# Modulation vectors of a two-layer trunk: slice products moved from TensorE to VectorE

## The diff under test

Fifteen of the sixteen later groups are no longer multiplied by TensorE. VectorE multiplies each slice by the condition's column, a scalar for each partition, and adds it to one of two 128 x 1024 sums (gather_slice); after the eighth slice TensorE sums each over the partitions with a column of ones (sum_group). The slots for arriving slices go from four to two, the other two hold the sums. Groups of stages 0, 2 and 3: three beside the input loop, two beside the output loop. The second of these is summed within the norm. Group 7 (MOD_CONV) stays as it was, within the convolution's norm. Nothing of the modulation remains beside the GLU loop or in `units_of_input`. The loops with gathers are unrolled in part.

```diff
+MOD_IN = {0: (2, 3, 4), 2: (8, 9, 10), 3: (13, 14, 15)}
+MOD_OUT = {0: (5, 6), 2: (11, 12), 3: (16, 17)}
+MOD_CONV = 7
+IN_SLICES = ((0,), (1, 2), (3, 4), (5, 6), (7,), ())
+OUT_SLICES = (0, 1, 2, 3, 4, 6, 7, 9)
+        mod_raws, mod_sums = mod_raw[:, 0:2], mod_raw[:, 2:4]
...
+            def load_slice(g, k):
+                if g == MOD_CONV and 2 <= k < 4:
+                    sp.wait_ge(mod_summed, gathered_before(g))
+                else:
+                    sp.wait_ge(mod_used, KC * g + k - (3 if g == MOD_CONV and k >= 4 else 1))
+                n = k % 4 if g == MOD_CONV else k % 2
+                src = w_mod[g // 9, k * P:(k + 1) * P, g % 9 * D:(g % 9 + 1) * D]
+                sp.dma_start(mod_raw[:, n], src).then_inc(mod_in[n], 16)
...
+            def gather_slice(g, k):
+                if k:
+                    dve.wait_ge(mod_used, KC * g + k)
+                dve.wait_ge(mod_in[k % 2], slice_there(g, k))
+                for n in range(2):
+                    if k == 0:
+                        last = dve.tensor_scalar(mod_sums[:, n], mod_raws[:, 0], cond[:, 0, n:n + 1], None, ALU.mult)
+                    else:
+                        last = dve.scalar_tensor_tensor(mod_sums[:, n], mod_raws[:, k % 2], cond[:, k, n:n + 1], mod_sums[:, n],
+                                                        ALU.mult, ALU.add)
+                last.then_inc(mod_used, 1)
...
                     # VectorE, input loop
                         for q in range(2):
-                            if q and beside is not None:
-                                copy_mod(mod_in_chunk[s], beside)
+                            if group is not None:
+                                for k in IN_SLICES[half + q]:
+                                    gather_slice(group, k)
+                                if half + q == 5:
+                                    copy_mod(group)
...
                             dve.wait_ge(silu_ready, f0 + 2 * pair + q + 1)
                             dve.tensor_tensor(act_full[:, q], silu_g[:, q], bank[q][:, 0:T], ALU.mult).then_inc(act_ready, 1)
...
                     # VectorE, output loop
                             if q < units:
                                 lower_w(v0 + 12 * i + q + RING, q % RING)
+                            if s in MOD_OUT and q in OUT_SLICES:
+                                gather_slice(MOD_OUT[s][i], OUT_SLICES.index(q))
...
                     # TensorE
+            def sum_group(g0, i=0):
+                pe.wait_ge(mod_copied, i + g0)
+                pe.wait_ge(mod_used, KC * i + KC * (g0 + 1))
+                for n in range(2):
+                    for j in range(4):
+                        mm = pe.matmul(mod_ps[MOD_COLS * j:MOD_COLS * (j + 1), :], sum_w[:, n, :], mod_sums[:, n, MW * j:MW * (j + 1)],
+                                       start=(n == 0), stop=(n == 1))
+                mm.then_inc(mod_summed, 1)
...
-            def variance(norm, beside=()):
+            def variance(norm, conv=False, late=()):
...
-                    if o < BEFORE_NORM and beside:
-                        mod_slice(beside[0], 0, o)
+                    if o < BEFORE_NORM and conv:
+                        mod_slice(MOD_CONV, o)
                     else:
                         keep_warm(1)
+                    if o == 2:
+                        for g in late:
+                            sum_group(g)
...
                     # TensorE, units_of_input
-                    for g in beside:
-                        mod_slice(g, 0, k)
...
                     # TensorE, GLU loop
-                                if i or j >= 2:
-                                    m = 4 * i + j - 2
-                                    mod_slice(mod_glu[0], m // KC, m % KC)
```

More of the change, by code:

```diff
@@ L184, in program @@
             carrier = sb("carrier", [P, 14], F32, region)
-        mod_rows = [square[:, half, 0:MW] for half in range(2)]
+        mod_rows = square[:, 0, 0:MW]
         out_rows = x[:, :, :].rearrange("p o t -> p (o t)").rearrange("p (t c) -> p t c", c=D)
@@ L231, in program @@
         mean_ps, var_ps = bank[4], bank[5]
-        mod_ps = [bank[6][:, half * MW:(half + 1) * MW] for half in range(2)]
-        mod_turned_ps = [bank[7][:, half * 2 * P:(half + 1) * 2 * P] for half in range(2)]
+        mod_ps = bank[6][:, 0:MW]
+        mod_turned_ps = bank[7][:, 0:2 * P]
         def systems_ps(ps):
@@ L258, in program @@
         mod_in = [sem(f"mod_in{n}") for n in range(4)]
-        mod_early_in = [sem(f"mod_early_in{n}") for n in range(KC // 2 + KC)]
+        mod_early_in = [sem(f"mod_early_in{n}") for n in range(KC // 2 + KC - 1)]
+        mod_summed = sem("mod_summed")
         mod_used = sem("mod_used")
@@ L439, in program, with gathered_before, slice_there @@
         ffns = [sum(is_ffn[:s]) for s in range(7)]
[L441 to L456, removed]
+        mod_raws, mod_sums = mod_raw[:, 0:2], mod_raw[:, 2:4]
+        mod_late = {s: MOD_OUT[s][1:] if s in MOD_OUT else () for s in range(stages)}
+        def gathered_before(g):
+            return g - MOD_FIRST - (g > MOD_CONV)
+        def slice_there(g, k):
+            if g == MOD_CONV:
+                return (64 * gathered_before(g) if k % 4 < 2 else 0) + 16 * (k // 4 + 1)
+            return 64 * gathered_before(g) + 32 * (g > MOD_CONV) + 16 * (k // 2 + 1)
         BEFORE_NORM = 4
@@ L487, in ffn_in_units, with load_in_slice, load_out_slices @@
+            def load_in_slice(s, n):
+                load_slice((MOD_IN[s] + MOD_OUT[s])[n // KC], n % KC)
+            def load_out_slices(s, at):
+                for n in range(2 * KC - 2):
+                    if 12 * (n // KC) + OUT_SLICES[n % KC] + 2 * RING == at:
+                        load_slice(MOD_OUT[s][(n + 2) // KC], (n + 2) % KC)
+            def ffn_in_units(s, pair, first=False, which=range(4)):
                 wv = ffn_of(s)[0].rearrange("(k p) m -> p k m", p=P)
-                for j in range(4):
+                for j in which:
@@ L489, in ffn_in_units @@
                     col = (j % 2) * DFF + (j // 2) * P
[L490 to L505, removed]
@@ L507, in load_glu_slice, with ffn_out_unit, after_unit @@
-            def load_glu_slice(m):
-                load_mod(mod_glu[0], m // KC, m % KC)
+                    load_unit(UNIT0[s] + 4 * pair + j, j, wv[:, :, ds(pair * (2 * P) + col, P)], first=first)
+            def ffn_out_unit(s, n):
+                wv = ffn_of(s)[1].rearrange("(k p) m -> p k m", p=P)
+                a, b = FFN_THIRDS[n % 3]
+                load_unit(UNIT0[s] + 2 * FC + n, n % RING, wv[:, a:b, n // 3 * P:(n // 3 + 1) * P], b - a)
+            def after_unit(s, n):
+                if s and s - 1 in MOD_OUT:
+                    load_out_slices(s - 1, 3 * KC + n)
@@ L526, in _ @@
                 if is_ffn[s]:
[L527 to L534, removed]
-                    else:
[L536 to L543, removed]
+                    if s:
+                        for j in range(4):
+                            ffn_in_units(s, 0, which=range(j, j + 1))
+                            after_unit(s, j)
+                    ffn_in_units(s, 1)
+                    if s in MOD_IN:
+                        for n in range(2):
+                            load_in_slice(s, n)
+                        ffn_in_units(s, 2)
+                        for n in range(18):
+                            for k in IN_SLICES[n % 6]:
+                                load_in_slice(s, n // 6 * KC + k + 2)
+                            if n < 16:
+                                ffn_in_units(s, 3 + n // 2, which=range(n % 2 * 2, n % 2 * 2 + 2))
+                            else:
+                                for j in range(2):
+                                    ffn_out_unit(s, n % 2 * 2 + j)
+                    else:
+                        with sp.Fori(2, FC // 2) as i:
                             ffn_in_units(s, i)
@@ L550, in _ @@
                         sp.dma_start(w_ab[:, :, :], dn_w_in[0, :, DN_BLOCKS * P:].rearrange("(k p) m -> p k m", p=P)).then_inc(w_ab_in, 16)
[L551 to L555, removed]
+                    for n in range(RING if s in MOD_IN else 0, 3 * KC):
+                        ffn_out_unit(s, n)
+                        if s in MOD_OUT:
+                            load_out_slices(s, n)
                 elif s == 1:
@@ L567, in _ @@
                         load_first(n)
-                    load_norm_slices(mod_norm_chunk[0], 0)
-                    for n in (4, 5):
+                        after_unit(s, n)
+                    for n in range(RING, 2 * KC):
                         load_first(n)
[L571 to L580, removed]
+                    for n in range(RING):
+                        load_second(n)
                     for k in range(BEFORE_NORM):
-                        load_mod(mod_conv[0], 0, k)
-                    for n in range(4, KC):
+                        load_slice(MOD_CONV, k)
```

(144 more changed lines are left out.)

109 lines of the change are left out of this document (38 added, 71 removed).

## The program it belongs to

```python
m = silu(cond) @ w_mod[l] + b_mod[l]          # [2, 9 * 1024], l = 0, 1
# l = 0: mixer is a convolution module; l = 1: a bidirectional gated DeltaNet
x = LN(alpha * x + 0.5 * m2 * swiglu_ffn(x * (1 + m1) + m0, w_in, w_out))
x = LN(alpha * x +       m5 * mixer(x * (1 + m4) + m3))
x = LN(alpha * x + 0.5 * m8 * swiglu_ffn(x * (1 + m7) + m6, w_in, w_out))

def swiglu_ffn(h, w_in, w_out):               # 1024 -> 2 * 2816, 2816 -> 1024
    a = h @ w_in
    return (silu(a[..., 2816:]) * a[..., :2816]) @ w_out
```

## Where the time went without the edit

| | before |
|---|---|
| median of three runs | 1848.44 us |
| profiled execution, its own time | 1851.65 us |
| its span | 1849.9 us |
| TensorE matmul busy | 1775.9 us (96%) |
| VectorE busy | 974.5 us (53%) |
| ScalarE busy | 794.9 us (43%) |
| GpSimd busy | 303.5 us (16%) |
| granted TensorE clock, mean | 0.992 |
| DMA | 255.35 MB, 138 GB/s |
| TensorE's share of the chain that ended last | 86% (VectorE 5%, DMA 3%) |

### Its profile

One profiled execution on the slowest core, in us unless ns is written; L12 is line 12 of the kernel. 1 busy time (PEld: TensorE's weight loads), 2 busy tenths in 40 slices (PEclk: granted clock), 3 DMA queues, 4 the chain that ended last, 5 costly groups with the idle time before them and its releaser, 6 DMA issues.

```text
span 1849.9 us, 30214 instructions
## 1 busy us (share of the span) xinstructions
PE 1775.9 (96%) x11201; PEld 1651.8 (89%) x11201; DVE 974.5 (53%) x1674; ACT 794.9 (43%) x1305; POOL 303.5 (16%) x293
## 2 busy tenths in 40 slices
PE   5999999999999999999999999999999999999997
PEld 3889999688678999996999997999988877999996
DVE  3434444688765444446434445879455557344444
ACT  1323332578735444325444423655533335444321
POOL 1100000278430000001000002444312131000000
PEclk8999999999999999999999999999999999999999
DMA  9674445575358444455444445433100043444541
GB/s 336 209 237 123 122 137 173 194 228 172 109 170 280 125 120 128 135 173 194 117 133 123 133 126 167 113 103 103 49 15 14 12 129 107 132 122 127 156 121 55
DMA packets 370261, 255.35 MB, mean 138 GB/s; under 512 B 9747, under 2 KB 350339, under 8 KB 370179
## 3 DMA queue, kind: packets, MB, share of 16 engines
q1 hardware_dynamic: 369392, 253.94, 45.4%
q10 hardware_dynamic: 787, 0.32, 0.1%
HBM read 251.60 MB, written 2.62 MB: 137 GB/s over the span
## 4 chain that ended last, share of the span: by engine, by line
PE 86%; DVE 5%; DMA 3%; ACT 2%; issue 1%; POOL 1%; SPq 1%; DVEq 0%; POOLq 0%; ACTq 0%
PE bank L1715 25%; PE bank L1717 24%; PE bank L1716 24%; PE bank L1784 3%; DMA mod_raw<-in_w_mod 3%; PE bank L1943 2%; PE bank L1748 1%; POOL conv L666 1%; SPq L514 1%; PE bank L1955 1%; ACT diag L1038 1%; PE bank L1924 1%; PE bank L1981 1%; PE bank L1993 1%; PE bank L1904 1%
## 5 line engine op out<-in xcount | busy, mean ns | idle before, releaser
L1715 PE MATMUL bank<-h_hi,w_hi 128*128 128x384 f32 x1920 | 654.6, 341 | 6.3 <-POOL h_lo L647 3.0
L1717 PE MATMUL bank<-h_hi,w_lo 128*128 128x384 f32 x1920 | 643.6, 335 | 0.0
L1716 PE MATMUL bank<-h_lo,w_hi 128*128 128x384 f32 x1920 | 643.3, 335 | 0.0
L1110 DVE TENSOR_TENSOR w_lo<-w_raw,w_hi 128x1024 fp32r<-128x1024 f32 x308 | 396.4, 1311 | 192.6 <-ACT w_hi L784 192.4
L784 ACT ACTIVATE w_hi<-w_raw 128x1024 fp32r<-128x1024 f32 x336 | 344.5, 1051 | 317.7 <-PE bank L1717 297.7
L1715 PEld LDWEIGHTS bank<-h_hi,w_hi 128*128 128x128 f32 x1920 | 361.4, 188 | 38.6 <-issue 27.3
L1716 PEld LDWEIGHTS bank<-h_lo,w_hi 128*128 128x128 f32 x1920 | 361.4, 188 | 0.3
L1717 PEld LDWEIGHTS bank<-h_hi,w_lo 128*128 128x128 f32 x1920 | 361.1, 188 | 0.0
L1715 PE MATMUL bank<-act_hi,w_hi 128*128 128x384 f32 x704 | 236.7, 336 | 0.0
L1717 PE MATMUL bank<-act_hi,w_lo 128*128 128x384 f32 x704 | 236.2, 335 | 0.0
L1716 PE MATMUL bank<-act_lo,w_hi 128*128 128x384 f32 x704 | 236.2, 335 | 0.0
(11 more groups left out here) (351 smaller groups left out, 1729.2 us busy)
## 6 DMA issues: line engine op xcount, KB each, us to landing
w_raw<-in_ffn_w_in SPq DMA_DIRECT2D x176, 512.0 KB, 4.7
mod_raw<-in_w_mod SPq DMA_DIRECT2D x132, 512.0 KB, 5.3
w_raw<-in_ffn_w_out SPq DMA_DIRECT2D x64, 448.0 KB, 3.7
w_raw<-in_ffn_w_out SPq DMA_DIRECT2D x32, 512.0 KB, 4.0
w_raw<-in_dn_w_in SPq DMA_DIRECT2D x32, 512.0 KB, 4.0
w_raw<-in_cv_w SPq DMA_DIRECT2D x24, 512.0 KB, 4.1
mod_early<-in_w_mod SPq DMA_DIRECT2D x12, 512.0 KB, 9.7
w_raw<-in_dn_w_out SPq DMA_DIRECT2D x8, 512.0 KB, 4.1
```

Of the source, the lines that this page charges most:

```text
L1110: dve.tensor_tensor(w_lo[:, slot], w_raw[:, slot], w_hi[:, slot].bitcast(F32), ALU.subtract).then_inc(w_lo_ready, 1)
L1715: pe.matmul(ps, w_hi[:, w_slot, k], a_hi, start=start, stop=False)
L1716: pe.matmul(ps, w_hi[:, w_slot, k], a_lo, start=False, stop=False)
L1717: return pe.matmul(ps, w_lo[:, w_slot, k], a_hi, start=False, stop=stop)
```

## A guess before measuring

TensorE was taken to bound the loops where the change acts, busy 96% of the span. Removed work gives 61 us, less 16 for sums and 3 for VectorE's lag: 42 us, so 1806 us, range 1785 to 1830.

## Measured

Faster: a run takes 1.4% less time than it did.

The changed kernel takes 1824.23 us (median of four runs, 1823.23 to 1825.59), against 1850.76 us of the kernel before in the same comparison (four runs, 1847.67 to 1855.61): ratio 0.9855, 95% interval 0.9829 to 0.9880, so 26.5 us or 1.4% faster. The forecast was 1806, range 1785 to 1830. Two of those four runs of the kernel before were long ones (1853.08 and 1855.61): over all its 23 runs in this comparison and the two later ones the median is 1848.09, against which the changed kernel is 23.9 us faster.

What follows compares the result with a forecast made beforehand.

Steps and rivals of the forecast that it cites:

- VectorE can take 290 us more: VectorE in the loops: 120 slices of two passes add 290 us, mostly in idle time; 3 us on the path.
- Behind four norms, 7.5 us each, 30 in all: First units behind four norms: without the interleaved second group, some 7.5 us saved per norm, 30 us in all.
- The slices of stage 0's loop cost 0.77 us each, 18.5 in all: Stage 0's loop: removing 24 slices between weight units from TensorE's path saves 0.77 us each, 18.5 us.
- Each sum costs 1.3 us on TensorE, twelve in loops, 16 us: TensorE in the loops: twelve added sums, twice the records of one slice, cost 1.3 us each, 16 us.
- GLU loop 6 us: GLU loop: of 12.3 us for 16 removed slices, 6 us counted, since VectorE and GpSimd are nearly full there.
- A first group hides behind VectorE's chain and gives nothing: In each norm: the first modulation group hides behind VectorE's own chain, so removing it gives nothing.
- The other side: late slices with two slots, 60 us: Loops: late slices delay low weights, costing TensorE 0.5 us for each of 120 slices; about 1863 us; slower 0.05.

Runs made afterwards that it cites:

- a second profile of nearly the same kernel: The kernel before with one edit: slices 6 and 7 of group 1, at the start, share one semaphore as in the changed kernel; 1848.55 us in one run.

## Afterwards

### Why the prediction was right in direction, and what it mis-sized

The kernel got faster by 26.5 us in the comparison with the forecast (1850.76 to 1824.23, ratio 0.9855), and by 23.9 against the median of all 23 runs of the kernel before (1848.09). **The main cause is that matmuls on modulation slices no longer stand between TensorE's weight matmuls.** With filler matmuls alone put back, without loads, copies or waits, the changed kernel took 1839.89 us (+15.7) when they stood behind the four norms, and 1843.39 us (+19.2) when they stood in the loops of stage 0 and the GLU: 34.9 us together, added up from two kernels. The new sums over the partitions take about 18 us back: three output loops at +2.0 us each, and an input loop at +4.1, in stage 3 seen alone and in stages 0 and 2 inside their smaller totals (3 x 2.0 + 3 x 4.1). The balance: 34.9, and by 0.66 us a slice an estimated 5.3 for the eight slices of stage 2 that were not put back, less 18 for the sums and 1.6 for a longer convolution, is 20.6 of the 23.9, and some 3 us stay open. The profile of the kernel before was of a longer execution (1851.65 us): two norms took 3.9 us more in it than in a second profile of nearly the same kernel, by a lower granted clock in both and a late slice in one.

- *VectorE can take 290 us more, since it falls about 1 us behind in a half with two slices and catches up.* Right. The passes measured 0.75 and 1.28 us (busy +266 us), the halves 9.37 us against TensorE's 8.32. I had allowed 3 us on the path, and none was seen: with half of VectorE's passes over the slices left out the kernel took 1823.15 us and each loop was as long as with all of them, to 0.1 us. The slack of the low weights carried it: in stage 0's loop they were finished 4.2 us or more ahead of TensorE where VectorE gathers nothing, and 1.0 us ahead at the narrowest place where it does.
- *Behind four norms, 7.5 us each, 30 in all.* This step was mis-sized most: 5.0, 5.6, 3.5 and 5.5 us, 19.6 in all, and 15.7 where the stretches of before are taken from executions at full clock. I took nearly the whole wait between the last h_lo (357.1) and the copy (364.48). But without the second group the pair still ends 2.1 us behind the last h_lo (349.69 to 351.80), not "within about a microsecond"; the first norm itself came 1.0 us later to its reciprocal (8.79 against 7.80 us), behind a VectorE instruction on 16 columns that began during a memset of GpSimd and took 1.13 us instead of 0.20; and of the wait that I read about 2 us were no property of the code. In that execution a slice came later, TensorE's granted clock had fallen to 0.76 in the window from 343 to 350 us, and ten warming matmuls, whose result is not used, took 4.06 us, against 2.47 at full clock in another profile of nearly the same kernel. What the interleaved matmuls themselves cost is a rate: 1.84 us a chunk on TensorE against 1.52 on VectorE, so 2.6 us in a pair. In the convolution, where GpSimd delivers a chunk each 1.14 us, it is 5.3.
- *The slices of stage 0's loop cost 0.77 us each, 18.5 in all.* Mis-sized: 0.66 us, 15.8 in all, measured by putting them back. Two of a group's eight stand together and share the slower step at the border. The net of that loop was 10.9 us (12.2 by the starts of ScalarE's silu_g, which a late start of VectorE doesn't blur), where my terms gave 18.5 less three sums.
- *Each sum costs 1.3 us on TensorE, twelve in loops, 16 us.* In the input loop the estimate was near: 4.1 us for three groups in stage 3, 1.4 each. An output loop took 2.0 instead: of its stretches of 66 weight matmuls, the one with the sum grew by 1.20 us and the one with the transposes by 0.37, and the later ones by 0.2 for a reason that was not found. It isn't VectorE, since half of its passes changed nothing there. It hangs on the sum's matmuls: with half of each sum left out the later stretches grew by 0.1 only, and the kernel took 1820.06 us, 4.2 less.
- *GLU loop 6 us.* Measured 6.0, but the convolution behind it then took 1.6 us longer, so 4.4 net. Matmuls put back return 3.5 of the 6.0, with a convolution 0.6 us shorter, so 2.9 of the 4.4; the rest was not isolated.
- *A first group hides behind VectorE's chain and gives nothing.* Norm 3 had only such a group and lost it: from its start to that of norm 4 it was 396.59 us before and 396.63 after, and norm 4 to the first pair behind it 24.92 and 24.91. In norm 2 it was not quite nothing: in the profile at full clock TensorE still waited for two slices there and made its first weight matmul 13.25 us into the norm, after the change 12.75.
- *The other side: late slices with two slots, 60 us.* It didn't happen. Over the loops of the three stages (53 to 1125 us) the trace shows no wait of VectorE for a slice: two slots were enough.

The term most in error is that of the norms: 30 us forecast, 19.6 measured by the profiles, some 10 of the 16 us by which the forecast of 42 us was too large. The output loops' sums (6.0 us for three, forecast 3.9), stage 0's slices (15.8, forecast 18.5) and the longer convolution (1.6, forecast nothing) make up most of the rest.

### What to carry to other kernels

In this kernel work interleaved on a busy engine cost its own time only where that engine set the pace; where another engine delivers the operands, it costs the difference of the two rates per chunk, so compare the rates rather than the wait at the end. An in-order engine can be overbooked for a few rounds, if the average fits and its results have slack: here 1 us a round for three rounds was free. Before a wait is counted as gain, look at the granted clock of that very stretch, and if possible at a second profile. And where a comparison has few runs, the size of a gain moves with them: 26.5 us against four runs of the kernel before, 23.9 against 23.

### What the runs showed of the hardware

- After a wait for slices in a norm the granted clock of TensorE (1.0 is its 2.4 GHz level, 0.5 its 1.2 GHz level) was 0.76 over 343 to 350 us in one profile and 1.00 in another with the same code there. Ten warming matmuls took 4.06 instead of 2.47 us by it, and norm 2 was 1.7 us longer; norm 0 was 2.2 longer, by the clock and a late slice together. In the changed kernel the granted clock was 0.5 from 523.8 to 527.2 us, inside norm 1, and that norm with its pair took 24.92 us, against 24.87 for norm 2 at full clock. At the start, the weight matmuls ran at half rate (one each 0.32 us instead of 0.17, granted clock 0.5) for 3.0 to 5.8 us with identical start code. The Trainium skill, "TensorE: Matmul & The Clock Gate", section "Part 1: The HAM clock gate (the "warmup" mystery)", says that the gate's timing relative to the kernel varies from run to run; these starts agree.
- Two-operand fp32 passes over 128x1024 took 1.28 us with a scalar in them and 1.22 without; the one-operand pass with a scalar took 0.75.
- In the output loop, behind the sum and the transposes, 66 weight matmuls took 11.66 us instead of 11.44, in all three stages alike and with or without half of VectorE's passes, and 11.53 with half of each sum left out. The cause is open.
- A VectorE instruction on 128x16 elements that began 0.25 us into a memset of GpSimd of 1.35 us took 1.13 us, elsewhere 0.17 to 0.25. And GpSimd's additions of 128x384 in the output loops took 1.92 us in the median with all of VectorE's passes over the slices, 1.02 with half of them and 1.02 before the change.
